# Weight tiles of 512 columns for the token-major products of a decoder layer on 8 cores

### What does this kernel compute?

```python
m = silu(c) @ w_ada + b_ada                       # 6 x 1024 columns: sh1, sc1, ga1, sh2, sc2, ga2
h = rmsnorm(x, g_mix) * (1 + sc1) + sh1
q, k, v, z, xbc, dt = split(h @ w_in)             # 1024 -> 3080
mix = concat(attention(q, k, v), ssd(z, xbc, dt)) @ w_out        # 1024 x 1024
x = x + ga1 * mix
h2 = rmsnorm(x, g_ffn) * (1 + sc2) + sh2
u = relu(h2 @ w_up)                               # 1024 -> 4096
y = rmsnorm(x + ga2 * ((u * u) @ w_down), g_final)               # 4096 -> 1024
```

### Which lines change?

A slot keeps its 1 MB but may now hold 512 rows by 512 columns, for q, z, `out`, `up` and the first half of `down`; its token tile is then 12 matmuls of 512 columns into a whole bank. An `out` slot covers one half of the rows of w_out, so `out_s` uses slots 0 and 1 up, and slots 2 and 3 follow the attention half. `down` has one block of 512 columns (slots 0 to 7) and two of 256 (slots 8 to 15). The bias of `ada` is added once for a pair of slots, as four matmuls of 128 columns in the four column groups, in place of two after each slot. The residual sums take 512 columns at once where the bank has them, and the wait for the residual moves from ahead of `ada` 20 to ahead of `ada` 22.

```diff
     ("pvt", 8), ("ada", 18), ("att_t", 3), ("val", 6), ("pvt", 7), ("att_v", 1), ("att_v", 2), ("ada", 19), ("mix", 1), ("val", 8), ("val", 7),
-    ("att_v", 3), ("o", 0), ("out_s", 0), ("gmod", 1), ("out_s", 1), ("out_s", 2), ("mix", 0),
+    ("att_v", 3), ("o", 0), ("out_s", 0), ("gmod", 1), ("out_s", 1), ("mix", 0),
 ]
...
-OUT_BANKS = (4, 5, 1, 7)
+OUT_BANKS = (4, 1)
...
-        return [("w_ada", 0, n * IT)]
+        return [("w_ada", 0, n * IT, IT)]
...
-        return [("w_in", 0, w_in[n] + i * IT) for i in range(1 if n == "C" else 2)]
+        if n == "C":
+            return [("w_in", 0, w_in[n], IT)]
+        return [("w_in", i * D // 2, w_in[n], 2 * IT) for i in range(2)]
...
-        return [("w_in", 0, w_in[kind] + n * P)] if n % 2 == 0 else []
+        return [("w_in", 0, w_in[kind] + n * P, IT)] if n % 2 == 0 else []
...
-        return [("w_out", 0, n * IT)]
+        return [("w_out", (1 - n // 2) * D // 2, n % 2 * 2 * IT, 2 * IT)]
...
-        return [("w_up", 0, n * IT)]
+        return [("w_up", n % 2 * D // 2, n // 2 * 2 * IT, 2 * IT)]
...
-        return [("w_down", n % 4 * D, n // 4 * IT)]
+        return [("w_down", n * D // 2, 0, 2 * IT)] if n < 8 else [("w_down", n % 4 * D, n // 4 * IT, IT)]
...
-ORDER = [("ada", j) for j in EARLY] + MIDDLE + MIXERS + TAIL
+ORDER = [("ada", j) for j in EARLY] + MIDDLE + [("out", i[1]) if i[0] == "out_s" else i for i in MIXERS] + TAIL[2:]
...
-            w = ap.rearrange("p (k c) -> p k c", k=KT)
-            return w[:, :, h * P:(h + 1) * P] if BY_COLS[s] else w[:, KT // 2 * h:KT // 2 * (h + 1), :]
+            w = ap.rearrange("p (k c) -> p k c", c=STREAM[WIDE[s]][3])
+            rows = w.shape[1] // 2
+            return w[:, :, h * P:(h + 1) * P] if BY_COLS[s] else w[:, rows * h:rows * (h + 1), :]
...
-            return high_of(s)[0][:, h * SLOT // 2:(h + 1) * SLOT // 2].rearrange("p (k c) -> p k c", c=P if BY_COLS[s] else IT)
+            return high_of(s)[0][:, h * SLOT // 2:(h + 1) * SLOT // 2].rearrange("p (k c) -> p k c", c=P if BY_COLS[s] else STREAM[WIDE[s]][3])
...
-            return [3] if item == TAIL[-1] else [k // 4 - 1] if kind == "down" and k >= 4 and k % 4 == lag else []
+            return [2] if item == TAIL[-1] else [k // 4 - 2] if kind == "down" and k in (8 + lag, 12 + lag) else []
+        def down_cols(c):
+            return slice((c > 0) * (c + 1) * IT, (c + 2) * IT)
...
-            return [w.rearrange("p (k c) -> p k c", k=KT) for w in (high_of(s)[0], slot_r(n))]
+            return [w.rearrange("p (k c) -> p k c", c=STREAM[n][3]) for w in (high_of(s)[0], slot_r(n))]
...
-                n, bank = FIRST["ada", j], bk[4 if j < 16 or j in (20, 21) else 5]
+                n, bank = FIRST["ada", j], bk[4 if j < 16 or j in (22, 23) else 5]
...
-                    ins = mm(bank[r:r + 2, cols], cT[:, 2 * f:2 * f + 2], w[:, f, :], start=(f < 4), stop=(f >= 4 + 2 * biased))
-                if biased:
+                    ins = mm(bank[r:r + 2, cols], cT[:, 2 * f:2 * f + 2], w[:, f, :], start=(f < 4 and not (biased and j % 2)),
+                             stop=(f >= 4 and not biased))
+                if biased and j % 2:
...
-                    for q in range(2):
-                        half = slice(j % 2 * IT + q * P, j % 2 * IT + (q + 1) * P)
-                        ins = mm(bank[32 * q:32 * q + 2, half], cst[0:8, K_HOT8 + 2 * c:K_HOT8 + 2 * c + 2], bada[:, half],
+                    for q in range(4):
+                        quarter = slice(q * P, (q + 1) * P)
+                        ins = mm(bank[32 * q:32 * q + 2, quarter], cst[0:8, K_HOT8 + 2 * c:K_HOT8 + 2 * c + 2], bada[:, quarter],
...
-            def out_half(k, half):
-                w = [x[:, 4 * half:4 * half + 4, :] for x in parts(pe, FIRST["out", k])]
-                return token_tile(bk[OUT_BANKS[k]][0:OWN, 0:IT], w, (mh, ml), 0, OWN,
-                                  range(4 * half, 4 * half + 4), half == 1, half == 0)
+            def out_tile(k):
+                half = 1 - k // 2
+                token_tile(bk[OUT_BANKS[k % 2]][0:OWN, :], parts(pe, FIRST["out", k]), (mh, ml), 0, OWN,
+                           range(4 * half, 4 * half + 4), half == 1, half == 0).then_inc(used_sem[PLACE[FIRST["out", k]]], 1)
...
-                        out = b0[0:m, i * IT:(i + 1) * IT]
-                        token_tile(out, half_parts(pe, s, 0), (hh, hl), m0, m, range(0, KT // 2), True, False).then_inc(S("first_half"), 1)
-                        token_tile(out, half_parts(pe, s, 1), (hh, hl), m0, m, range(KT // 2, KT), False, True)\
+                        out, w = (b0[0:m, 0:IT], KT // 2) if n == "C" else (b0[0:m, :], KT // 4)
+                        last = i == len(slots_of(item)) - 1
+                        token_tile(out, half_parts(pe, s, 0), (hh, hl), m0, m, range(2 * w * i, 2 * w * i + w), i == 0, False)\
+                            .then_inc(S("first_half"), 1)
+                        token_tile(out, half_parts(pe, s, 1), (hh, hl), m0, m, range(2 * w * i + w, 2 * w * (i + 1)), False, last)\
...
-                    out_half(n, 1)
+                    out_tile(n)
...
-            for k in range(4):
-                s = FIRST["out", k]
-                if k == 3:
-                    turned(pe, ("pvt", GROUPS))
-                if k == 3:
-                    out_half(k, 1)
-                out_half(k, 0).then_inc(used_sem[PLACE[s]], 1)
+            for k in (2, 3):
+                out_tile(k)
...
             ins.then_inc(S("add_ps"), 1)
-            pe.wait_ge(S("x_new"), 2)
             for j in GATE2:
+                if j == 22:
+                    pe.wait_ge(S("x_new"), 1)
                 ada(j, True)
...
                     pe.wait_ge(S("relu"), g - 1)
-                token_tile(bk[g % 2][0:OWN, k % 2 * IT:(k % 2 + 1) * IT], parts(pe, s), (mh, ml), 0, OWN, range(KT), True, True)\
+                token_tile(bk[g % 2][0:OWN, :], parts(pe, s), (mh, ml), 0, OWN, range(4 * (k % 2), 4 * (k % 2) + 4), k % 2 == 0, k % 2 == 1)\
                     .then_inc(used_sem[PLACE[s]], 1)
...
             for k in range(16):
-                c, kg, s = k // 4, k % 4, FIRST["down", k]
+                s = FIRST["down", k]
                 if k == 1:
                     turn_u(7)
-                if c == 0:
-                    pe.wait_ge(S("u_low"), 2 * kg + 2)
-                token_tile(bk[(4, 5, 0, 1)[c]][0:OWN, 0:IT], parts(pe, s), (uh, ul), 0, OWN,
+                if k < 8:
+                    pe.wait_ge(S("u_low"), k + 1)
+                    token_tile(bk[4][0:OWN, :], parts(pe, s), (uh, ul), 0, OWN, range(4 * k, 4 * k + 4), k == 0, k == 7)\
+                        .then_inc(used_sem[PLACE[s]], 1)
+                    continue
+                kg = k % 4
+                token_tile(bk[k // 4 - 2][0:OWN, 0:IT], parts(pe, s), (uh, ul), 0, OWN,
                            range(8 * kg, 8 * kg + 8), kg == 0, kg == 3).then_inc(used_sem[PLACE[s]], 1)
...
-                if kind == "out" and k % 2 == 1:
-                    half = k // 2
-                    act.wait_ge(S("x_new"), 2 * half + 2)
+                if kind == "out" and k >= 2:
+                    half = k - 2
+                    act.wait_ge(S("x_new"), half + 1)
...
-                if kind == "out" and k % 2 == 1:
-                    half = k // 2
+                if kind == "out" and k >= 2:
+                    half = k - 2
...
-                    for i in range(2):
-                        add_rows(bk[OUT_BANKS[2 * half + i]], half * TP + i * IT, IT, 0).then_inc(S("x_new"), 1)
-                    v.wait_ge(S("x_new"), 2 * half + 2)
+                    add_rows(bk[OUT_BANKS[half]], half * TP, TP, 0).then_inc(S("x_new"), 1)
+                    v.wait_ge(S("x_new"), half + 1)
...
-                    used(v, FIRST["down", 4 * c + 3])
+                    used(v, FIRST["down", 4 * c + 7])
...
-                    add_rows(bk[(4, 5, 0, 1)[c]], c * IT, IT, 3).then_inc(S("x_last"), 1)
+                    cols = down_cols(c)
+                    add_rows(bk[(4, 0, 1)[c]], cols.start, cols.stop - cols.start, 3).then_inc(S("x_last"), 1)
...
-            v.wait_ge(S("last_squares"), 4)
-            v.tensor_reduce(small[0:OWN, M_RN:M_RN + 1], small[0:OWN, M_YS:M_YS + 4], AX, ALU.add).then_inc(S("x_sum"), 1)
+            v.wait_ge(S("last_squares"), 3)
+            v.tensor_reduce(small[0:OWN, M_RN:M_RN + 1], small[0:OWN, M_YS:M_YS + 3], AX, ALU.add).then_inc(S("x_sum"), 1)
...
-        "weights": np.stack([i[m][0][r:r + D, c:c + IT].reshape(KT, P, IT).transpose(1, 0, 2).reshape(P, SLOT)
-                             for m, r, c in STREAM]),
+        "weights": np.stack([i[m][0][r:r + P * SLOT // n, c:c + n].reshape(SLOT // n, P, n).transpose(1, 0, 2).reshape(P, SLOT)
+                             for m, r, c, n in STREAM]),
```

(5 more changed lines are left out.)

### Where does the old version spend its time?

One profiled execution on the slowest core, in us unless ns is written; L12 is line 12 of the kernel. 1 busy time (PEld: TensorE's weight loads), 2 busy tenths in 40 slices (PEclk: granted clock), 3 DMA queues, 4 the chain that ended last, 5 costly groups with the idle time before them and its releaser, 6 DMA issues.

```text
span 361.6 us, 7643 instructions; the slowest of 8 cores (351.3 to 361.6 us)
## 1 busy us (share of the span) xinstructions
PE 322.6 (89%) x2862; PEld 264.3 (73%) x2862; DVE 222.7 (62%) x346; ACT 180.8 (50%) x256; POOL 80.5 (22%) x86
## 2 busy tenths in 40 slices
PE   2778599989999999978899898989899999999992
PEld 0543288758687898767788556686698999999992
DVE  2033683877977587014635445568796877788882
ACT  1412442463475744237262513652586887866641
POOL 1000088001463654432652342000010000000000
PEclk9995679999999999999999999999899999999997
DMA  7999999999799997571658489589999999999911
GB/s 166 308 323 356 329 300 330 265 341 334 261 314 296 312 324 243 162 242 34 232 153 276 143 276 306 155 307 327 320 307 345 343 338 324 342 353 339 362 75 33
DMA packets 18583, 98.50 MB, mean 272 GB/s; under 512 B 3735, under 2 KB 3996, under 8 KB 9076
## 3 DMA queue, kind: packets, MB, share of 16 engines
q1 hardware_dynamic: 12708, 79.98, 67.2%
q0 software_dynamic: 5840, 18.04, 16.5%
HBM read 96.87 MB, written 1.14 MB: 271 GB/s over the span
## 4 chain that ended last, share of the span: by engine, by line
PE 65%; DMA 17%; DVE 5%; issue 4%; ACT 3%; another core or an unknown queue 3%; SPq 1%; POOL 1%; DVEq 0%; ACTq 0%
PE bank L636 26%; DMA ring<-in_weights 14%; PE bank L617 10%; PE bank L618 10%; PE bank L562 4%; DMA pages<-in_pages_v,idx 3%; PE bank L776 2%; PE bank L596 1%; PE bank L658 1%; PE bank L863 1%; PE bank L628 1%; PE bank L629 1%; PE bank L568 1%; ACT arena L955 1%
## 5 line engine op out<-in xcount | busy, mean ns | idle before, releaser
L636 PE MATMUL bank<-ring_r,arena_r 128*72 128x256 f32 (+1 forms) x224 | 62.6, 279 | 0.0
L617 PE MATMUL bank<-arena_r,high_r 128*128 128x260 f32 x224 | 60.6, 292 | 1.6 <-DVE ring_r L373 1.6
L618 PE MATMUL bank<-arena_r,high_r 128*128 128x260 f32 x224 | 58.3, 282 | 0.7 <-issue 0.7
L531 POOL DMA_INDIRECT pages<-in_pages_k,idx x32 | 38.3, 1198 | 89.9 <-PE bank L776 48.2
L636 PE MATMUL bank<-high_r,arena_r 128*72 128x256 f32 (+1 forms) x304 | 55.7, 284 | 1.3 <-DVE arena_r L1287 1.3
L617 PEld LDWEIGHTS bank<-arena_r,high_r 128*128 128x128 f32 x224 | 42.2, 188 | 9.3 <-issue 9.3
L955 ACT ACTIVATE arena<-bank 128x512 f32<-128x512 f32 (+7 forms) x55 | 24.0, 479 | 39.7 <-PE bank L618 13.9
L618 PEld LDWEIGHTS bank<-arena_r,high_r 128*128 128x128 f32 x224 | 42.1, 188 | 0.6 <-issue 0.6
L636 PEld LDWEIGHTS bank<-high_r,arena_r 128*72 128x72 f32 (+1 forms) x304 | 39.0, 142 | 4.3 <-issue 4.3
L531 POOL DMA_INDIRECT pages<-in_pages_v,idx x32 | 32.6, 1018 | 42.3 <-PE bank L658 31.1
L636 PE MATMUL bank<-pages_r,arena_r 128*72 128x256 f32 x224 | 40.1, 280 | 0.3 <-DVE ring_r L405 0.2
(11 more groups left out here) (269 smaller groups left out, 597.6 us busy)
## 6 DMA issues: line engine op xcount, KB each, us to landing
ring<-in_weights SPq DMA_DIRECT2D x53, 1024.0 KB
arena<-in_weights SPq DMA_DIRECT2D x15, 1024.0 KB, 14.8
vtk<-in_weights SPq DMA_DIRECT2D x4, 1024.0 KB
arena<-in_x_feat SPq DMA_DIRECT2D x2, 1040.0 KB, 9.6
arena<-in_gains SPq DMA_DIRECT2D x2, 288.0 KB
pages<-in_pages_k,idx POOLq DMA_INDIRECT x32
pages<-in_pages_v,idx POOLq DMA_INDIRECT x32, 5.0
near<-bias_table POOLq DMA_DIRECT2D x2, 192.0 KB, 10.8
```

The lines of the kernel that those rows point to most:

```text
L531: pool.indirect_dma_start(pages[:, g % 2, q * TP:(q + 1) * TP], None, src, bass.IndirectOffsetOnAxis(idx[:, page:page + 1], 0)).then_inc(l ...
L617: mm(b0[0:m, 0:HF], w_[:, f, c0:c0 + m], x[:, f, 0:HF], start=st, stop=en)
L618: ins = mm(b1[0:m, 0:HF], w_[:, f, c0:c0 + m], x[:, f, HF:T], start=st, stop=en)
L636: ins = mm(out, x_[:, f, m0:m0 + m], w_[:, j, :], start=start and j == 0 and k == 0, stop=stop and j == len(fs) - 1 and k == 2)
```

### What were the times without the change?

| what | before |
|---|---|
| time, median of 3 (lowest, highest) | 368.8 us (366.96, 370.89) |
| span of the profiled execution, slowest core (all cores) | 361.6 us (351.3 to 361.6) |
| PE busy | 322.6 us (89%), 2862 matmuls |
| DVE, ACT busy | 222.7 us (62%), 180.8 us (50%) |
| bytes moved | 98.50 MB, mean 272 GB/s |
| chain that ended last | PE 65%, DMA 17%, DVE 5%, issue 4% |

### Did it help?

The kernel now needs 0.78% less time.

Over 20 runs of each, the median went from 368.57 us (365.57 to 372.4) to 365.09 us (363.22 to 379.45). The ratio is 0.9922, with a 95% interval of 0.9895 to 0.9949: 2.9 us faster, between 1.9 and 3.9. On another chip, where the kernel before had a median of 366.93 us over 21 runs, the same change gave 0.9896 (0.9857 to 0.9935).

What follows compares the result with a forecast made beforehand. The prediction held TensorE and the weight loads nearly level, with gain depending on how early the stream saturates; 1.5 us from the release, 1.5 upstream and 1 for out and the last two pairs made 4.0, giving 364.8 us, range 360.5 to 369.5.

Steps and rivals of the forecast that it cites:

- TensorE and the loads are nearly level in the tail, and the loads decide at the end: In up and down: a slot's matmuls take 2.81 us, its megabyte 3.09 us; loads set the time only near the end.
- a wide slot takes 2.68 us, 0.14 less than a narrow one: In q, z, out, up, half of down: about 10 ns assumed paid once per instruction, 4.5 us saved in all.
- one bias per pair saves 0.31 us, 2.5 us in all: In ada: adding the bias once per pair of slots saves 0.31 us for each of eight pairs, 2.5 us.
- 2.5 us of all TensorE's savings reach the end: Counted as gain: 1.5 us of 2.4 upstream (q, z, six pairs), plus 1 us for out and the last two pairs.
- out and the last two pairs give 1 us, with 7.23 us behind the attention half becoming 5.4: After the attention half, two slots of twelve wide matmuls, 5.4 us, replace 7.23; with the last two ada pairs, 1 us.
- the earlier release is worth 1.5 us of 4.8 us of idle time: Out slots 0 and 1, released ahead of the attention half, fill part of the stream's 4.8 us idle; 1.5 us taken.
- The way to slower, by crowded page gathers and a longer norm chain: Earlier loads crowd gathers before the attention half; 512-column residual steps delay up: 372 us; slower by over 1%, chance 0.1.
- a sum of 4.0 us: Whole kernel: 1.5 us from the release, 1.5 us upstream, 1 us for out and the last two pairs.
- faster by over 1%: Outcome class for the whole kernel's time, given chance 0.5.
- the class that was given 0.4: Outcome class for the whole kernel's time: within 1% of the kernel before, chance 0.4.

### Why the time came out near the forecast, and which terms did not

The main cause of the gain is the early release of two out slots. From 250 us on the weight stream (1 MB slots) runs at 334 to 339 GB/s (to 330 us, mean of the cores, all eight profiled executions) without a pause, and the last load of the chain landed 17.7 us ahead of the end before and 17.3 us after; so the end is set by how much is loaded by 250 us. Before, the stream stood idle for 2.0 of the 15 us from 235 to 250 us (2.6 us if counted around the attention half of `out` in each core), because the out slots were freed only behind that half. With out slots cut by rows, two are used up and freed ahead of it, and the idle time is 0.2 us either way; the mean of the eight cores' spans fell by 2.4 us (standard error 0.5, second chip). With all of the change's arithmetic kept and only that release withheld, the kernel took 1.0033 times the time of the kernel before (0.9989 to 1.0078), against 0.9896 (0.9857 to 0.9935) for the whole change on the same chip: the gain was gone.

- **That TensorE and the loads are nearly level in the tail, and the loads decide at the end: right.** Behind 290 us both long pieces of waiting in the chain after are loads (15.28 and 18.41 us); before there was one, 16.47 us. On the rate, the Trainium skill, "DMA: Bandwidth & Descriptors", section Specifications, puts the limit of the memory behind one core at about 358 GB/s; this trace has 340 GB/s at a DMA share of 1.01, 5% under it.
- **That a wide slot takes 2.68 us, 0.14 less than a narrow one: wrong.** It takes 2.77 us (12 matmuls, 231 ns each, against 117 ns at 256 columns). The prediction charged the 10 ns above one column per clock to the instruction; two thirds of it grows with the columns. A line through the two points has 0.445 ns for each column and 3 ns for each instruction, at a granted clock of 1.00. The Trainium skill, "TensorE: Matmul & The Clock Gate", section "Wait — 56ns, not 53.3ns?", states N ÷ 2.4 GHz plus about 2.5 ns from start to start. The trace agrees with the fixed part and not with the slope, which is 0.417 ns there; the measurement decides. So 32 wide slots save 1.3 us of TensorE and not 4.5, and the wide tiles of q, z, up and down alone gave a ratio of 1.0014 (0.9978 to 1.0050).
- **That one bias per pair saves 0.31 us, 2.5 us in all: right in size** (0.62 to 0.33 us a pair). **That 2.5 us of all TensorE's savings reach the end: too much.** The bias alone moved the mean of the eight cores' spans by 0.8 us. Taking out all bias matmuls, 5.0 us of TensorE, moved it by 1.1 us, and TensorE stood idle for 2.7 us more ahead of out meanwhile: most of what was saved there went into waiting.
- **That out and the last two pairs give 1 us, with 7.23 us behind the attention half becoming 5.4: the piece nearly right (5.75 us), the gain of out wrong.** The first two tiles are whole 512-column tiles and lie ahead of the half, on the same chain: that stage went from 5.2 to 6.6 us, the one behind from 8.9 to 7.4. TensorE breaks even over out. The last two pairs of ada slots did shorten their stage by 0.8 us.
- **That the earlier release is worth 1.5 us of 4.8 us of idle time: the worth right, the stock of idle time read too wide.** The out part alone moved the mean span by 1.6 us (standard error 0.35). But 3.35 of the 4.8 us lie from 230 to 235 us, ahead of the release, and stayed (DMA share 0.33 before and 0.24 after, slowest cores). Withheld from the whole change, the release cost 4.3 us (standard error 0.7). That is more than it is worth against the kernel before, as it then comes later than there; 0.7 us of it is the last ada slot arriving late, a wait that neither the kernel before nor the change has, and 3.1 us a longer up and down (cores 4 to 7).
- **The way to slower, by crowded page gathers and a longer norm chain, did not come.** From the start of the h2 transposes to up's first matmul it is 2.2 us after and 2.5 us before.

So the forecast of 364.8 us stands on a sum of 4.0 us where the ratio gives 2.9: the release was sized well, TensorE's savings were sized at 2.5 us and brought about 0.6 by the parts tried alone (0.8 for the bias, minus 0.2 for the wide tiles). That it lies only 0.3 us from the measured 365.09 us is in part luck, as the two medians differ by more (3.5 us) than the ratio says. The likeliest outcome named, faster by over 1%, did not come; 0.8% lies in the class that was given 0.4. Open is how much of the 0.8 us of the bias is real: it is seen in the cores' mean spans and not in the ratio.

### What carries over to other kernels?

Where a weight stream saturates its queue to the end, look for the last stretch in which it stood idle and ask which buffer it waited for: reordering so that a buffer is used up earlier is worth more there than taking work from the compute engine. Cutting slots along the rows that are ready first, instead of along output columns, frees whole slots without saving the compute engine any time. Longer matmuls save only the fixed part of each instruction, 3 ns here, so measure the period of a short one before counting on it.

### What did the runs show of the hardware?

- From 256 to 512 moving columns of this float32 form the period of a matmul went from 117 to 231 ns, although its weight loads fell from 264.3 to 229.7 us of busy time over the kernel: the loads that went had cost TensorE no time.
- Four bias matmuls of 128 columns in four column groups take 0.33 us, as long as two of them in two groups (0.31 us).
- In the slowest core of the profile after, TensorE was idle for 1.4 of the 5 us ahead of 230 us, waiting for a page gather. Its granted clock was then 0.50 (1.2 GHz) for the next 5 us and 0.85 in the 5 after; the first twelve wide matmuls of out took 3.41 us there, against 2.77 for the next twelve (windows, then two rows of the chain).

```profile
225.00:230.00 5.00, 3.62 (x59) 1.84 (x57) 2.27 (x2) 3.00 (x4) 0.00 (x0) 0.97 0.83 246
230.00:235.00 5.00, 4.31 (x31) 3.15 (x32) 2.49 (x2) 1.91 (x1) 0.00 (x0) 0.50 0.24 52
```

```profile
235.47 3.41 PE bank L644 x12
...
239.74 2.77 PE bank L644 x12
```
